# Ten transformer phases on one core: another order in the mixers and at the phase ends, and a first phase loaded and converted in parts

## The diff under test

The first phase: the constants (with the identity) are loaded from ScalarE's queue; x comes in halves of its first 128 tokens, and its other 128 tokens behind chunks 0 and 1; chunk 0 is loaded in four parts and chunk 1 in four, and both are split in five (`PARTS`), with TensorE waiting for each part. The positions come last, and the angles of the rotary tables are reduced inside the first feed-forward phase instead of ahead of everything on VectorE.

The phase ends: in a feed-forward phase the split of the next phase's chunk 0 comes before the last tanh (ScalarE) and the last SwiGLU step (VectorE), and that of chunk 1 before the last activations' high part on ScalarE. In mix2 the last merged halves come before the splits of the next phase on both engines. In a layer norm only the step that needs 1/sigma waits for it. At the entry of the first mix2 half 0 of the activations' low part is made one step earlier.

mix1: TensorE does panel 6 before the transposes of rope 4 and those of rope 5 behind panel 7; panel 3 is cut up, two parts going between the transposes of rope 1. ScalarE and VectorE follow with splits 14 and 15. mix2: the forget product goes between the two transposes of K.

```diff
@@ -223,7 +223,10 @@
         waits_met = sem("waits_met")
-        x_loaded = [sem(f"x_loaded{tok}") for tok in range(TT)]
+        x_loaded = [sem(f"x_loaded{part}") for part in range(3)]
+        part_loaded = [sem(f"part_loaded{i}") for i in range(3)]
+        part_hi = sem("part_hi")
+        part_lo = sem("part_lo")
         pos_loaded = sem("pos_loaded")
@@ -385,6 +388,28 @@
+        PARTS = [(0, 0, 512), (0, 512, 1024), (0, 1024, CH), (1, 0, 1024), (1, 1024, CH)]
+        EARLY_PARTS = [0, 1, 3]
+        def act_part(act, i):
+            h, lo, hi = PARTS[i]
+            if i in EARLY_PARTS:
+                act.wait_ge(part_loaded[EARLY_PARTS.index(i)], 32 if i == 3 else 16)
+            else:
+                act.wait_ge(raw_loaded[h], 32)
+            act.activation(W_HI[slot(0, h)][:, lo:hi], w_raw[:, h, lo:hi], ACT.Copy).then_inc(part_hi if i in EARLY_PARTS else hi_done, 1)
+        def dve_part(dve, i):
+            h, lo, hi = PARTS[i]
+            if i in EARLY_PARTS:
+                dve.wait_ge(part_hi, EARLY_PARTS.index(i) + 1)
+            else:
+                dve.wait_ge(hi_done, h + 1)
+            dve.tensor_tensor(W_LO[slot(0, h)][:, lo:hi], w_raw[:, h, lo:hi], W_HI[slot(0, h)][:, lo:hi].bitcast(F32),
+                              ALU.subtract).then_inc(part_lo if i in EARLY_PARTS else lo_done, 1)
         def dve_split(dve, ph, g, i, n=CH):
@@ -431,11 +456,22 @@
                 for h in range(2):
-                    pe.wait_ge(lo_done, chunk_no(g, h) + RING)
+                    by_part = ph == 0 and tok == 0
                     pe.wait_ge(xT_lo_done, ph * 4 + (2 * tok + h + 1))
-                    mm = pe_part(pe, slot(ph, h), banks[tok], tok, 4 * h, 2, h == 0, False, xT_hi, xT_lo, n)
+                    if by_part and h == 0:
+                        for t in range(2):
+                            pe.wait_ge(part_lo, t + 1)
+                            pe_part(pe, slot(ph, h), banks[tok], tok, t, 1, t == 0, False, xT_hi, xT_lo, n, col=t * PANEL)
+                    else:
+                        if by_part:
+                            pe.wait_ge(part_lo, 3)
+                        else:
+                            pe.wait_ge(lo_done, chunk_no(g, h) + RING)
+                        pe_part(pe, slot(ph, h), banks[tok], tok, 4 * h, 2, h == 0, False, xT_hi, xT_lo, n)
                     if tok == 0 and h == 1:
                         pe_transposes(pe, ph, 1, 0)
+                    if by_part:
+                        pe.wait_ge(lo_done, chunk_no(g, h) + RING)
                     mm = pe_part(pe, slot(ph, h), banks[tok], tok, 4 * h + 2, 2, False, h == 1, xT_hi, xT_lo, n, col=2 * PANEL)
@@ -444,8 +480,8 @@
-        def act_xT(act, ph, tok):
-            for half in range(2):
+        def act_xT(act, ph, tok, halves=(0, 1)):
+            for half in halves:
                 act.wait_ge(xT_psum, ph * 4 + (2 * tok + half + 1))
@@ -469,10 +505,12 @@
-            load_in(g, 0, 0, 0)
-            if after_first is not None:
-                after_first()
-            load_in(g, 1, 0, 1)
+            if after_first is None:
+                load_in(g, 0, 0, 0)
+                load_in(g, 1, 0, 1)
+            else:
+                after_first([w_raw[:, h, :].rearrange("p (t s c) -> p t s c", t=4, s=2) for h in range(2)],
+                            [w_in[h, :, :, :, 0:256] for h in range(2)])
             load_in(g, 2, 1, 0)
@@ -634,12 +672,12 @@
             act_split(act, ph, g, 32)
+            prefetch(0)
             tanh(FJ - 1)
-            prefetch(0)
+            prefetch(1)
             hT(FJ - 1, last_hi)
-            prefetch(1)
-        def dve_ffn(dve, ph, h_scale, prefetch, before_last=None):
+        def dve_ffn(dve, ph, h_scale, prefetch, angles=None):
             g, f = G[ph], FFNS.index(ph)
@@ -672,6 +710,8 @@
             hT(1, hT_hi, hT_lo)
+            if angles is not None:
+                angles[0](dve)
             with dve.Fori(1, FJ - 4) as j:
@@ -681,10 +721,10 @@
             step(FJ - 3, g, 24)
+            if angles is not None:
+                angles[1](dve)
             dve_split(dve, ph, g, 27)
             hT(FJ - 3, hT_hi, hT_lo)
-            if before_last is not None:
-                before_last()
             dve_split(dve, ph, g, 28)
@@ -744,11 +784,12 @@
             dve.wait_ge(gb_loaded, ph * 32 + 32)
-            dve.wait_ge(rstd_ready, rstd_no)
             for n in range(2):
...
                                          ALU.subtract, ALU.mult).then_inc(ln_step[tok], 1)
+                if n == 0:
+                    dve.wait_ge(rstd_ready, rstd_no)
                 dve.wait_ge(ln_step[tok], ph * LN_STEPS + 6 + n)
@@ -775,13 +816,13 @@
         jobs1 += [("rope", 4, t) for t in range(TT)]
-        jobs1 += [("rope", 5, t) for t in range(TT)]
...
         jobs1 += value_jobs("B")
+        jobs1 += [("rope", 5, t) for t in range(TT)]
         jobs1 += [("oT", "B", t) for t in range(TT)]
@@ -809,7 +850,7 @@
-        jobs2 = [("qk", 0, t) for t in range(TT)] + [("f",)] + [("qk", 1, t) for t in range(TT)] + [("c",), ("cT",)]
+        jobs2 = [("qk", 0, 0), ("f",), ("qk", 0, 1)] + [("qk", 1, t) for t in range(TT)] + [("c",), ("cT",)]
         jobs2 += [("score", "D", u) for u in range(6)] + value_jobs("D") + [("oT", "D", t) for t in range(TT)]
@@ -875,17 +916,25 @@
+            def panel_part(i, h, tok, k0=0, nk=4, n=PANEL):
+                chunk = M.last_chunk(i) - 1 + h
+                if k0 == 0 and tok == 0:
+                    pe.wait_ge(lo_done, chunk_no(g, chunk) + RING)
+                if k0 == 0 and h == 0 and i >= 2:
+                    pe.wait_ge(M.m_free[i % 2][tok], l * M.m_uses[i % 2] + i // 2)
+                mm = pe_part(pe, slot(ph, chunk), m_banks(i)[tok], tok, 4 * h + k0, nk, h == 0 and k0 == 0,
+                             h == 1 and k0 + nk == 4, xT_hi, xT_lo, n, col=k0 * PANEL)
+                if k0 + nk == 4:
+                    if tok == 1:
+                        mm.then_inc(chunk_used, 1)
+                    elif h == 1:
+                        mm.then_inc(M.panel_ready, 1)
             def panel(i, n=PANEL):
-                first = M.last_chunk(i) - 1
                 for h in range(2):
-                    pe.wait_ge(lo_done, chunk_no(g, first + h) + RING)
                     for tok in range(TT):
-                        if h == 0 and i >= 2:
-                            pe.wait_ge(M.m_free[i % 2][tok], l * M.m_uses[i % 2] + i // 2)
-                        mm = pe_part(pe, slot(ph, first + h), m_banks(i)[tok], tok, 4 * h, 4, h == 0, h == 1, xT_hi, xT_lo, n)
-                        if h == 1 and tok == 0:
-                            mm.then_inc(M.panel_ready, 1)
-                    mm.then_inc(chunk_used, 1)
+                        panel_part(i, h, tok, n=n)
@@ -981,16 +1030,16 @@
-            return take, freed, panel, values, o_transposes, branch, merged_transposes, out_products
+            return take, freed, panel, panel_part, values, o_transposes, branch, merged_transposes, out_products
...
             M = M1
-            (take, freed, panel, values, o_transposes, branch, merged_transposes,
+            (take, freed, panel, panel_part, values, o_transposes, branch, merged_transposes,
              out_products) = pe_common(pe, M, ph, l, l)
-            def rope_transposes(r):
-                for tok in range(TT):
+            def rope_transposes(r, toks=range(TT)):
+                for tok in toks:
                     b, dst = take(("rope", r, tok))
@@ -1016,21 +1065,26 @@
             panel(2)
-            rope_transposes(1)
+            rope_transposes(1, (0,))
+            panel_part(3, 0, 0, 0, 2)
+            rope_transposes(1, (1,))
+            panel_part(3, 0, 0, 2, 2)
             freed(("rope", 1, 1))
             scores("index", None)
-            panel(3)
+            panel_part(3, 0, 1)
+            panel_part(3, 1, 0)
+            panel_part(3, 1, 1)
             rope_transposes(2)
...
             scores("score", "B")
+            panel(6)
             rope_transposes(4)
-            panel(6)
-            rope_transposes(5)
             values("B")
             panel(7)
+            rope_transposes(5)
             o_transposes("B")
@@ -1155,12 +1209,13 @@
             to_q_raw(5)
+            act_split(act, ph, g, 14)
             exps("B")
-            splits(7)
+            act_split(act, ph, g, 15)
+            p_transposed("B")
             for tok in range(TT):
...
                 act.activation(va[:, tok, :], A[tok][:, :], ACT.Copy).then_inc(M.m_free[0][tok], 1)
-            p_transposed("B")
             splits(8)
@@ -1430,13 +1485,13 @@
             dve_split(dve, ph, g, 12)
-            logits("B", {2: lambda: dve_split(dve, ph, g, 13)})
+            logits("B", {2: lambda: dve_split(dve, ph, g, 13), 4: lambda: dve_split(dve, ph, g, 14)})
             chosen()
             rope_copy(4)
-            splits(7)
-            rope_copy(5)
+            dve_split(dve, ph, g, 15)
```

(75 more changed lines are left out.)

## What the kernel has to compute

```python
def swiglu(x, w_in, w_out):
    gate, up = jnp.split(x @ w_in, 2, axis=-1)
    return (jax.nn.silu(gate) * up) @ w_out
...
def hybrid_mixer(x, cos, sin, w_in, sink_b, w_br_a, w_br_b, w_br_c, w_out):
    b, s, _ = x.shape
    proj = x @ w_in
...
    merged = (jax.nn.sigmoid(ga) * (o_a @ w_br_a)
              + jax.nn.sigmoid(gb) * (o_b @ w_br_b)
              + jax.nn.sigmoid(gc) * (o_c @ w_br_c))
    return merged @ w_out
...
    for l in range(DEPTH):
        x = layer_norm(DN_ALPHA * x + 0.5 * swiglu(x, ffn1_in[l], ffn1_out[l]), ln_g[l, 0], ln_b[l, 0])
        x = layer_norm(DN_ALPHA * x + hybrid_mixer(x, cos, sin, w_in[l], sink_b[l], w_br_a[l],
                                                   w_br_b[l], w_br_c[l], w_out[l]),
                       ln_g[l, 1], ln_b[l, 1])
        x = layer_norm(DN_ALPHA * x + 0.5 * swiglu(x, ffn2_in[l], ffn2_out[l]), ln_g[l, 2], ln_b[l, 2])
    return x
```

## Where the time went without the edit

| | before |
|---|---|
| time, median of 3 runs | 2078.65 us (2074.88 to 2079.15) |
| the profiled execution: time, span | 2075.86 us, 2074.1 us |
| TensorE busy | 2032.6 us, 98% |
| TensorE weight loads | 1816.1 us, 88% |
| VectorE busy | 1240.6 us, 60% |
| ScalarE busy | 903.6 us, 44% |
| GpSimd busy | 265.4 us, 13% |
| DMA | 358.33 MB, 173 GB/s on average |
| granted TensorE clock, mean | 0.991 of full speed |
| chain that ended last | TensorE 87%, VectorE 7%, GpSimd 3%, DMA 1%, ScalarE 1% |

### Its profile

How to read it: one execution, slowest core, us unless ns; L and a number is a source line. 1 busy time by engine, 2 the same in 40 slices (tenths; PEclk the granted TensorE clock), 3 DMA queues, 4 the chain that set the end, 5 groups by cost and what they waited for, 6 DMA issues and landing times.

```text
span 2074.1 us, 31161 instructions
## 1 busy us (share of the span) xinstructions
PE 2032.6 (98%) x12476; PEld 1816.1 (88%) x12476; DVE 1240.6 (60%) x1237; ACT 903.6 (44%) x1014; POOL 265.4 (13%) x209
## 2 busy tenths in 40 slices
PE   7999999999999999999999999999999999999999
PEld 7999878889998999878888998898799989878998
DVE  5557685575557555695567556566555565466554
ACT  4435445543343334355543444454444444543442
POOL 0000750020000000660010000323100021240000
PEclk9999999999999999999999999999999999999999
DMA  7555443456565556433365564545465553454553
GB/s 257 189 190 183 134 151 122 150 195 203 182 195 191 182 182 199 163 122 123 122 228 189 187 196 142 170 142 182 159 198 187 183 190 122 165 190 159 183 189 115
DMA packets 248914, 358.33 MB, mean 173 GB/s; under 512 B 24560, under 2 KB 164464, under 8 KB 248816
## 3 DMA queue, kind: packets, MB, share of 16 engines
q1 hardware_dynamic: 248816, 356.95, 52.5%
HBM read 355.85 MB, written 1.05 MB: 172 GB/s over the span
## 4 chain that ended last, share of the span: by engine, by line
PE 87%; DVE 7%; POOL 3%; DMA 1%; ACT 1%; issue 1%; SPq 0%; DVEq 0%; POOLq 0%; ACTq 0%
PE bankA L396 16%; PE bankA L398 16%; PE bankA L397 16%; PE bankO L396 11%; PE bankO L397 11%; PE bankO L398 11%; DVE w_lo L390 2%; PE bankO L913 1%; PE bankT L913 1%; DMA w_raw<-in_ffn_in_dram 1%; PE bankT L422 1%; DVE first_lo L390 1%; POOL rope_tmp L1237 1%; DVE stats L731 1%; PE bankT L896 1%
## 5 line engine op out<-in xcount | busy, mean ns | idle before, releaser
L390 DVE TENSOR_TENSOR w_lo<-w_raw,w_hi 128x2048 fp32r<-128x2048 f32 x298 | 694.8, 2339 | 376.6 <-ACT w_hi L381 376.6
L381 ACT ACTIVATE w_hi<-w_raw 128x2048 fp32r<-128x2048 f32 x298 | 564.7, 1900 | 452.5 <-PE bankA L398 321.8
L396 PE MATMUL bankA<-xT_hi,w_hi 128*128 128x256 f32 x1888 | 535.6, 284 | 0.0
L398 PE MATMUL bankA<-xT_hi,w_lo 128*128 128x256 f32 x1888 | 535.3, 284 | 0.0
L397 PE MATMUL bankA<-xT_lo,w_hi 128*128 128x256 f32 x1888 | 535.2, 283 | 0.0
L396 PEld LDWEIGHTS bankA<-xT_hi,w_hi 128*128 128x128 f32 x1888 | 362.8, 192 | 3.1 <-issue 0.7
L397 PEld LDWEIGHTS bankA<-xT_lo,w_hi 128*128 128x128 f32 x1888 | 362.8, 192 | 2.4
L398 PEld LDWEIGHTS bankA<-xT_hi,w_lo 128*128 128x128 f32 x1888 | 362.8, 192 | 0.0
L396 PE MATMUL bankO<-w_hi,xT_hi 128*128 128x512 f32 x432 | 173.9, 402 | 14.0 <-DVE xT_lo L1317 7.3
L398 PE MATMUL bankO<-w_hi,xT_lo 128*128 128x512 f32 x432 | 170.6, 395 | 0.0
L397 PE MATMUL bankO<-w_lo,xT_hi 128*128 128x512 f32 x432 | 170.5, 395 | 0.0
(11 more groups left out here) (368 smaller groups left out, 3057.6 us busy)
## 6 DMA issues: line engine op xcount, KB each, us to landing
w_raw<-in_w_in_dram SPq DMA_DIRECT2D x184, 512.0 KB, 4.5
w_raw<-in_ffn_in_dram SPq DMA_DIRECT2D x176, 512.0 KB, 4.7
w_raw<-in_ffn_out_dram SPq DMA_DIRECT2D x88, 512.0 KB, 4.2
w_raw<-in_w_ffn_in_dram SPq DMA_DIRECT2D x88, 512.0 KB, 4.7
w_raw<-in_w_ffn_out_dram SPq DMA_DIRECT2D x44, 512.0 KB, 4.2
w_raw<-in_w_out_dram SPq DMA_DIRECT2D x16, 512.0 KB, 4.5
w_raw<-in_w_o_dram SPq DMA_DIRECT2D x16, 512.0 KB, 4.3
w_raw<-in_w_br_b_dram SPq DMA_DIRECT2D x8, 512.0 KB, 4.5
```

The source lines that it names most:

```text
L381: act.activation(cut(W_HI[slot(ph, i)], n), cut(w_raw[:, i % RING, :], n), ACT.Copy).then_inc(hi_done, 1)
L390: dve.tensor_tensor(cut(W_LO[slot(ph, i)], n), cut(w_raw[:, i % RING, :], n), cut(W_HI[slot(ph, i)], n).bitcast(F32), ALU.subtract).then_i ...
L396: pe.matmul(dst, hi, whi, start=start, stop=False, skip_group_check=True)
L398: return pe.matmul(dst, lo, whi, start=False, stop=stop, skip_group_check=True)
```

## Timing with the edit

Run time went down by 1.3%.

| | before | after |
|---|---|---|
| time, median of 4 runs each | 2076.77 us (2074.01 to 2079.15) | 2048.76 us (2046.08 to 2050.15) |
| the profiled execution: time, span | 2075.86, 2074.1 us | 2049.36, 2047.4 us |
| TensorE busy | 2032.6 us | 2023.3 us |
| TensorE without a matmul (span less busy) | 41.5 us | 24.1 us |
| granted TensorE clock, mean | 0.991 | 0.997 |

The changed kernel takes 0.9866 of the time of before, with a 95% interval of 0.9854 to 0.9878: 28.0 us less, where 17 (against the first median) were forecast and 2053 us was the lower end of the range. Of the 26.7 us between the two profiled spans, 17.4 us are idle time of TensorE that is gone, nearly the whole forecast, and 9.3 us are shorter busy time for the same 12,476 matmuls, which the forecast did not have.

The account below looks back on a forecast made before the run. TensorE was taken to bound the kernel, with only its 41.5 us without a matmul to win. 5.5 + 6.5 + 6 + 3 - 4 = 17 us off 2078.65 gave about 2062 us, between 2053 and 2071.

Parts of the forecast that it names:

- Only the 41.5 us without a matmul can be won: Whole kernel: TensorE is busy for 2032.6 of 2074.1 us, so only its 41.5 us without a matmul can be gained.
- The end of mix2: Ends of mix2: with both low halves of the merged activations ahead of the prefetch, most of 7.3 us goes: 6.5.
- Panel 6 between the scores of B and the transposes: mix1: panel 6 ahead of the transposes that need the banks of B's scores; most of 6.6 us of waits goes: 6.
- The start: Kernel start: chunk 1 ready near 13.3 us instead of 17.53; 5.5 us gained, some of it open.
- 2 us of transfer: Start: moving the second half of x behind chunk 1 takes about 2 us out of its way, landing it near 11.2 us.
- a start with gaps may keep TensorE slow for longer: Start: reservation that gaps between the first products may prolong slow TensorE; no size given, part of the 5.5 us left open.
- The phase ends: Phase ends: the shorter way through them can win back the 3.0 us of waits before the first panels.
- The smaller waits: Smaller TensorE waits, some 10 us in all, were left as they are, with no gain counted.
- the new ones: New waits, not placed: 4 us taken back from the gain, since VectorE gets the same work in another order.
- The way to the other side: Five feed-forward ends: chunk 0 converted before the last tanh could hold the chain 5.12 us each; 26 us more, about 2088 us; slower 0.05.

## Looking back

### Why the prediction was right in its direction and too small

The measured outcome is 28.0 us less (0.9866 of before, interval 0.9854 to 0.9878), and the forecast was 17. Its main cause: TensorE's waits at a few fixed places in the mixers and at the phase ends were shortened by more than the new ones cost (idle time 41.5 to 24.1 us, 17.4 less), and with them went most of the stretches at the lower TensorE clock that followed (busy time 2032.6 to 2023.3 us, 9.3 less; what the granted clock lacked fell from 18.8 to 6.8 us).

**The step that failed: a wait was priced as its idle time alone.** "Only the 41.5 us without a matmul can be won" put the busy time at nothing, and a third of the gain came from there (9.3 of 26.7 us by the two traces, of which 4.1 behind the scores of B, 2.9 at the ends of mix2 and 2.5 at the entry of the first mix2). The idle time itself came out as the sum had it, 17.4 for 17 us. The lower clock was there to be seen: a mean granted clock of 0.991, which on 2074 us is 18.7 us, and the clock by windows of 20 us, down to 0.83 just behind the long waits. The forecast thought of a slow TensorE only at the start. That the waits bring the low clock is shown from both sides, for B and the ends of mix2. In the kernel before, matmuls that nobody reads were put into the waits, in one run into the two of 2.8 us in the mixers of the first block, in another into those of 3.7 and 3.6 us at the ends of mix2, and the stretches behind them then had a clock of 1.00. With the old order put back at either place, wait and low clock came back together. The Trainium skill says it in its page TensorE: Matmul & The Clock Gate, section Part 1: "the default state is throttled, and activity releases the throttle"; the windows and the filled waits bear this out. The low stretches behind the forget product, where TensorE did not wait, are not told by that sentence alone.

**The end of mix2 (forecast 6.5 us).** The forecast was that most of the two waits goes when the last merged halves come before the next phase's splits. The mechanism was right and the size short by the clock: putting this order back alone cost 7.4 us, 8.0 by its trace. Between the traces of before and after it is 5.3 us of idle time and 2.9 us of busy time. Of the latter, 1.2 and 1.8 us can be had by the clock alone: in the kernel before, 16 useless matmuls in each of these two waits shortened the stretches by so much and made the kernel 2.1 us faster, ratio 0.9990 (0.9981 to 0.9999).

**Panel 6 between the scores of B and the transposes (6 us).** Right that the 2.8 us waits go, and too narrow as a reason. The two stretches became 4.3 and 4.8 us shorter, 9.1 us by the traces (5.0 idle, 4.1 busy); with the order put back alone 5.0 us were lost by the medians. The clock alone is not what was won here: with the waits filled and the clock at 1.00 the stretches got only 0.2 and 0.7 us shorter, and TensorE waited 0.9 us anew for VectorE's next copy. In the first stretch VectorE is on the chain for 19 us. That the new order on VectorE (rope 5 copied later, a split moved up between the logits) is what let TensorE use the time is argued from this chain and not shown: TensorE's new order without VectorE's was not tried.

**The start (5.5 us).** Over-sized: putting it back cost 3.8 us, the traces show 3.5. The forecast's own steps gave only 4.2 us (chunk 1 ready at 13.3 instead of 17.53 us). They also took 2 us of transfer for the half chunk of x moved behind chunk 1; but the 4.3 us between the landings held chunk 1 and that half, so by that row half a chunk is 1.4 us. Chunk 1's second part was converted from 12.36 us (11.2 was forecast) and ready at 14.68 us (13.3). That did no harm: the first product that needs it started at 16.41 us, without a wait. What held TensorE was chunk 0's second half: a wait of 1.46 us up to 11.74 us, and then matmuls 0.42 us apart up to 14.5 us. In all 12 products went at that pace, where 10 had in the kernel before, so the first product's lead of 5.9 us (7.35 instead of 13.29 us) shrank to 3.5. That a start with gaps may keep TensorE slow for longer, the forecast had said and not priced.

**The phase ends (3.0 us).** Near: putting them back cost 3.4 us. The traces give 3.9 us, but for another reason: 1.1 us of idle time, since 1.2 us more wait for the normed activations stands against what was won, and 2.5 us of shorter busy time at the entry of the first mix2. The low clock at that entry is missing in the traced execution of the changed kernel alone; three kernels with the same order and the same wait there have it, and shorter low stretches behind the forget products instead. So which part of the kernel these 2.5 us belong to varies by execution, and that 3.9 is near 3.0 is in part luck.

**The smaller waits (0 us) and the new ones (4 us taken back).** New waits did come, 7.6 us by the list of waits, and smaller ones of 4.1 us went, 1.5 us of them by the forget product between the two transposes of K. Net of each other they are 3.5 us, close to the 4 us that were taken back. The idle time that the forecast named went nearly in full too: 4.4 us at the start, 6.6 around B, 7.3 at the ends of mix2 and 2.2 ahead of the first panels are 20.5 us for 21, each single one off by up to 1.1 us.

**The way to the other side** (a chunk not landed ahead of the last tanh, 5 us at each of five ends) did not come. With that order put back the kernel was slower, not faster. For the last activations TensorE waited once, 0.3 us in the first phase.

So the sum was right about the idle time and lacked the busy time that the lower clock had cost: 17.4 + 9.3 = 26.7 us by the traces, 28.0 by the medians.

### What to carry to other kernels

Price a wait of a busy TensorE as its idle time plus what the clock loses behind it: look at the granted clock by windows right after each long wait, where half of the length of a low stretch is the most that there is to win (the matmuls go twice as far apart there, 0.43 instead of 0.23 us). Whether it is won depends on what stands next: if another engine is on the chain behind the wait without a break, a faster TensorE only waits for it; here 0.2 and 0.7 us were won in such stretches and 1.2 and 1.8 us in the others. A cheap test for the clock's share is to fill the wait with matmuls that nobody reads, and to see first in the timeline that they stand at the wait.

### What the runs showed of the hardware that was not expected

Work that does nothing made a kernel faster: 32 matmuls of 128x512 added, 2.1 us less (0.2 to 3.9).

The clock also fell without any idle time ahead of it. In the changed kernel TensorE goes without a wait through the forget product, matmuls of 128x16 and 128x8, and in the midst of them the pace halves (from 0.11 to 0.21 us apart); the products behind are slow as well:

```profile
1305.01 0.26 PE L1620 MATMUL bankO<-wf,xT_hi 128*128 128x16 f32 x1
1305.12 0.35 PE L1622 MATMUL bankO<-wf,xT_lo 128*128 128x8 f32 x1
1305.33 0.36 PE L1620 MATMUL bankO<-wf,xT_hi 128*128 128x16 f32 x1
...
1307.52 0.63 PE L422 MATMUL bankA<-w_lo,xT_hi 128*128 128x512 f32 x1
```

A busy share of 100% in a window (1300 to 1320 us) thus doesn't mean full clock (0.83 there).

And a wait is not always followed by a fall. In the changed kernel the longest behind the start, 3.44 us ahead of 1282.93 us, was not (granted clock 1.00 from 1273 to 1283 us and no slow matmul behind it). The same wait of 3.48, 3.48 and 3.40 us was followed by slow matmuls in the kernels with the order around B, the end of mix2 and the start put back. The waits of 2.8 us in the mixers were followed by a low stretch in each of the six places where a trace has them unfilled (two each in the kernel before, in the one with only the waits of mix2 filled, and in the one with B's order put back).

The length of the low stretch behind the forget product changed from one execution to another as well, by some 1.6 us of time in each mix2. This is seen in the times too: of 17 executions of the kernel before, those with a mean granted clock of 0.988 took 2077.94 to 2079.59 us and those with 0.993 took 2073.76 to 2076.23 us. Single executions that differ by less than some 5 us say nothing here about an order of the work, unless the clock is compared along with them.
